# The first expert block's norm, router and choice of experts made inside the convolution's out-projection; token lists from bf16 broadcasts; small vectors on ScalarE's queue

**Trace summary.** The page is one execution under the profiler, slowest core; times in us unless marked ns, Lnnn a source line. Parts: engine busy times, 40 slices in busy tenths (PEclk is TensorE's granted clock), DMA queues, the critical chain, the costliest instruction groups (busy, mean ns, idle before and its releaser), DMA issues. The chain is left out here.

```text
span 2668.4 us, 30272 instructions
## 1 busy us (share of the span) xinstructions
PE 2373.0 (89%) x10377; PEld 1710.1 (64%) x10377; DVE 2049.9 (77%) x2546; ACT 1451.2 (54%) x1882; POOL 354.9 (13%) x304
## 2 busy tenths in 40 slices
PE   6999595799999999399997899999957999999990
PEld 3444285688888887354444667777656888888870
DVE  3999845799998887528999667774157999998875
ACT  2454631588888787216112444444315888887771
POOL 0888400100000000200121000000001000000002
PEclk9999797799999999699998899999957999999995
DMA  9200005799999998620002000000066999999985
GB/s 301 72 1 0 8 1 182 275 399 401 399 401 401 400 402 329 251 79 1 1 0 79 9 16 9 9 9 1 0 251 230 399 401 400 399 402 400 401 312 197
DMA packets 229091, 548.86 MB, mean 206 GB/s; under 512 B 15161, under 2 KB 31617, under 8 KB 228768
## 3 DMA queue, kind: packets, MB, share of 16 engines
q1 hardware_dynamic: 207648, 495.41, 49.2%
q0 software_dynamic: 13824, 50.34, 5.0%
q10 hardware_dynamic: 7536, 2.04, 0.4%
HBM read 497.42 MB, written 58.20 MB: 208 GB/s over the span
## 5 line engine op out<-in xcount | busy, mean ns | idle before, releaser
L1651 DVE TENSOR_TENSOR m_ring_low<-ring,m_hw 128x1024 fp32r<-128x1024 f32 x768 | 903.8, 1221 | 88.4 <-ACT m_hw L1318 73.8
L1318 ACT ACTIVATE m_hw<-ring 128x1024 fp32r<-128x1024 f32 x768 | 783.4, 1056 | 188.6 <-PE ps L93 99.8
L91 PE MATMUL ps<-m_hw,m_xhl 128*128 128x512 f32 x1024 | 408.3, 399 | 11.2 <-DVE m_xhl L1667 10.9
L92 PE MATMUL ps<-m_ring_low,m_xhl 128*128 128x512 f32 x1024 | 403.3, 394 | 0.0
L93 PE MATMUL ps<-m_hw,m_xhl 128*128 128x512 f32 x1024 | 401.0, 392 | 0.0
L91 PEld LDWEIGHTS ps<-m_hw,m_xhl 128*128 128x128 f32 x1024 | 193.7, 189 | 56.6 <-DVE m_xhl L1667 10.4
L334 PE MATMUL ps<-c_hnT,ring 128*128 128x512 f32 x512 | 223.2, 596 | 3.4 <-DVE c_hnT L379 3.4
L1264 POOL DMA_INDIRECT m_xg<-m_hr_dram,m_toku x64 | 78.3, 1224 | 1110.9 <-PE ps L1424 971.0
L793 PE MATMUL ps<-ring 128*128 128x512 f32 x512 | 223.4, 592 | 2.8 <-DVE a_score L999 2.8
L93 PEld LDWEIGHTS ps<-m_hw,m_xhl 128*128 128x128 f32 x1024 | 193.2, 189 | 43.6
L92 PEld LDWEIGHTS ps<-m_ring_low,m_xhl 128*128 128x128 f32 x1024 | 193.7, 189 | 39.4
(11 more groups left out here) (239 smaller groups left out, 3266.1 us busy)
## 6 DMA issues: line engine op xcount, KB each, us to landing
ring<-in_moe_w_gate_dram SPq DMA_DIRECT2D x64, 2048.0 KB, 18.4
ring<-in_moe_w_up_dram SPq DMA_DIRECT2D x64, 2048.0 KB, 19.0
ring<-in_moe_w_down_dram SPq DMA_DIRECT2D x64, 2048.0 KB, 18.5
y_dram<-m_hr SPq DMA_DIRECT2D x64, 512.0 KB, 15.5
ring<-in_conv_w_in_dram SPq DMA_DIRECT2D x16, 512.0 KB, 7.4
m_hr_dram<-m_hr SPq DMA_DIRECT2D x16, 512.0 KB, 2.9
ring<-in_attn_w_in_dram SPq DMA_DIRECT2D x4, 2048.0 KB, 22.3
y_dram<-in_x_dram SPq DMA_DIRECT2D x15, 512.0 KB, 18.8
```

The costliest lines, as they stand in the source:

```text
L91: pe.matmul(out, a_high, b_high, start=start, stop=False)
L92: pe.matmul(out, a_high, b_low, start=False, stop=False)
L1318: act.activation(hw[:, at % AHEAD, :], src, ACT.Copy).then_inc(high, 1)
L1651: dve.tensor_tensor(lowp(u, q), raw(u, q), hw[:, at % AHEAD, :].bitcast(F32), ALU.subtract).then_inc(low, 1)
```

**Starting point.**

| what | before |
| --- | --- |
| median of 3 runs (lowest to highest) | 2667.72 us (2665.27 to 2672.81) |
| the profiled execution's own time, its span | 2670.37 us, 2668.4 us |
| granted TensorE clock, mean | 0.936 of full |
| busy PE, VectorE, ScalarE, GpSimd | 89%, 77%, 54%, 13% |

**Task.**

```
for i in range(DEPTH):
    hn = rms_norm(h, mix_norm_g[i])
    mix = conformer_conv(hn, ...) if i == 0 else dsa_attention(hn, ...)
    h = h + mix
    h = h + hierarchical_moe(rms_norm(h, ffn_norm_g[i]), ...)
return rms_norm(h, final_norm_g)

def conformer_conv(h, w_in, b_in, w_dw, b_dw, ln_g, ln_b, w_out, b_out):
    a, gate = jnp.split(h @ w_in + b_in, 2, axis=-1)
    u = causal_depthwise_conv(a * jax.nn.sigmoid(gate), w_dw) + b_dw   # 31 taps
    return jax.nn.silu(layer_norm(u, ln_g, ln_b)) @ w_out + b_out

def hierarchical_moe(t, ...):
    g_logits = t @ w_group + b_group                 # 4 groups
    g_idx = argmax(g_logits); g_gate = softmax(g_logits)[g_idx]
    e_logits = (t @ w_router + b_router)[group g_idx]  # 8 experts of that group
    top_val, top_idx = lax.top_k(e_logits, 2)
    top_w = softmax(top_val) * g_gate
    # tokens sorted by expert into blocks of 128 rows; for each block of expert e:
    #   y = (silu(x @ w_gate[e]) * (x @ w_up[e])) @ w_down[e], weighted and added back
```

**Change tried.**

1. `conv_block`, start: all eight loads of `x` come first on SyncE's queue. The seven loads of small vectors, and the bias of the out-projection (`bout`), are issued by ScalarE. The norm's gain is turned on its own first; the other vectors are turned after tile 3. The bias is added to all of `h` on VectorE ahead of `glu(0)`.
2. `conv_block`, end: the router's weights are loaded during the taps. While TensorE runs the out-projection of tiles 4 to 7, each finished tile is squared, normed, stored to DRAM, turned, multiplied with the router (on TensorE between two halves of an output tile), and the choice of two experts is made on VectorE for tiles 0 to 3, 4 to 5 and 6 to 7 in turn.
3. `moe_block` of layer 0: it starts at the ranks. Lists are built by a few broadcast instructions of bf16 in place of 32 small float32 ones, token numbers as two bf16 parts, and the matmul of the lists is bf16 in place of float32. Expert 1's weights are loaded after the lists. The constants lie in the part of the ring that expert 1's gate weights take later.
4. Layer 1 runs the old `moe_block`, unchanged, as `moe_old`. One small scratch tile of the attention becomes a part of another.

The core of the diff; in the convolution:

```diff
+def choose_experts(dve, fr, logits, t0, t1, chain, chosen):
+
+
+
+    n = t1 - t0
+    ts = slice(t0, t1)
+    gmax, gp, m1, m2, p1 = (fr.small[:, q, ts] for q in (0, 1, 2, 3, 4))
+    lg, em, tmp = fr.lg[:, ts, :], fr.em[:, ts, :], fr.tmp[:, ts, :]
+    gl, gt = lg[:, :, 0:NG], tmp[:, :, 0:NG]
+
+    def bc(v, w):
+        return v.unsqueeze(2).to_broadcast([P, n, w])
+
+    def first_best(values, best, hit, pbest, w):
+
+        chain(dve.tensor_reduce(best, values, AX.X, ALU.max))
+        chain(dve.tensor_tensor(hit, values, bc(best, w), ALU.is_equal))
+        chain(dve.tensor_tensor(hit, hit, fr.pri[:, 0:w].unsqueeze(1).to_broadcast([P, n, w]), ALU.mult))
+        chain(dve.tensor_reduce(pbest, hit, AX.X, ALU.max))
+
+    chain(dve.tensor_tensor(lg, logits, fr.rbias.unsqueeze(1).to_broadcast([P, n, NR]), ALU.add))
+    first_best(gl, gmax, gt, gp, NG)
+    chain(dve.tensor_tensor(gt, gt, bc(gp, NG), ALU.is_equal))
+    chain(dve.tensor_scalar(gt, gt, NEG, -NEG, ALU.mult, ALU.add))
+    for t in range(n):
+        last = dve.tensor_tensor(em[:, t, :].rearrange("p (g n) -> p g n", g=NG),
+                                 lg[:, t, NG:NR].rearrange("p (g n) -> p g n", g=NG),
+                                 gt[:, t, :].unsqueeze(2).to_broadcast([P, NG, NPG]), ALU.add)
+    chain(last)
+    first_best(em, m1, tmp, p1, NE)
+    chain(dve.tensor_tensor(fr.oh[:, 0, ts, :], tmp, bc(p1, NE), ALU.is_equal))
+    chain(dve.scalar_tensor_tensor(em, fr.oh[:, 0, ts, :], -2 * NEG, em, ALU.mult, ALU.add))
+    first_best(em, m2, tmp, p1, NE)
+    chain(dve.tensor_tensor(fr.oh[:, 1, ts, :], tmp, bc(p1, NE), ALU.is_equal))
+    dve.tensor_tensor(fr.ohb[:, ts, :], fr.oh[:, 0, ts, :], fr.oh[:, 1, ts, :], ALU.add).then_inc(chosen, 1)
...
-            load_x(0)
-            for row, src in ((V_MIX, g.dram["mix_norm_g"]), (V_FFN, g.dram["ffn_norm_g"]), (V_BIN, g.dram["conv_b_in"]), (V_BDW, g.dram["conv_b_dw"]),
-                             (V_LNG, g.dram["conv_ln_g"]), (V_LNB, g.dram["conv_ln_b"])):
-                n = src.shape[0] * src.shape[1] // P
-                sp.dma_start(vrows[row:row + n, :], src.rearrange("l (r c) -> (l r) c", c=P)).then_inc(vec_loaded, 16)
-            sp.dma_start(wrows, g.dram["conv_w_dw"][0]).then_inc(vec_loaded, 16)
-            for i in range(1, T):
+            for i in range(T):
                 load_x(i)
...
-            sp.wait_ge(conv_done, KT)
-            sp.dma_start(bout, g.dram["conv_b_out"][0].partition_broadcast(P)).then_inc(bout_loaded, 16)
+            sp.wait_ge(unit_done, NU)
+            sp.dma_start(fr.wr[:, :, 0:NG], g.dram["moe_w_group"][0].rearrange("(k p) n -> p k n", p=P)).then_inc(route_loaded, 16)
+            sp.dma_start(fr.wr[:, :, NG:NR], g.dram["moe_w_router"][0].rearrange("(k p) n -> p k n", p=P)).then_inc(route_loaded, 16)
+            sp.dma_start(fr.gains, g.dram["ffn_norm_g"][0].partition_broadcast(P)).then_inc(route_loaded, 16)
+            sp.dma_start(fr.rbias[:, 0:NG], g.dram["moe_b_group"][0].partition_broadcast(P)).then_inc(route_loaded, 16)
+            sp.dma_start(fr.rbias[:, NG:NR], g.dram["moe_b_router"][0].partition_broadcast(P)).then_inc(route_loaded, 16)
+            for i in range(T):
+                sp.wait_ge(f_hr, i + 1)
+                sp.dma_start(g.hr_dram[0][i * P:(i + 1) * P, :], hr2[i % 2]).then_inc(f_stored[i % 2], 16)
             sp.wait_ge(fill, 16 * NOVER)
+            for u in range(2):
+                sp.wait_ge(f_stored[u], 16 * T // 2)
...
+            pool.wait_ge(unit_done, NU)
+            front_constants(pool, fr, fr_made)
...
+            def load_rows(row, src, arrived):
+                n = src.shape[0] * src.shape[1] // P
+                act.dma_start(vrows[row:row + n, :], src.rearrange("l (r c) -> (l r) c", c=P)).then_inc(arrived, 16)
+
+            load_rows(V_MIX, g.dram["mix_norm_g"], mix_loaded)
+            for row, src in ((V_FFN, g.dram["ffn_norm_g"]), (V_BIN, g.dram["conv_b_in"]), (V_BDW, g.dram["conv_b_dw"]),
+                             (V_LNG, g.dram["conv_ln_g"]), (V_LNB, g.dram["conv_ln_b"])):
+                load_rows(row, src, vec_loaded)
+            act.dma_start(wrows, g.dram["conv_w_dw"][0]).then_inc(vec_loaded, 16)
+            act.dma_start(bout, g.dram["conv_b_out"][0].partition_broadcast(P)).then_inc(bout_loaded, 16)
...
+
+            def square_out(i):
                 act.wait_ge(h_ready, i + 1)
-                if i == 0:
-                    act.wait_ge(act_high, T)
-                act.wait_ge(squared, T + i)
-                act.activation(sq, h[:, i, :], ACT.Square, accum_out=g.ssum[:, i:i + 1]).then_inc(squared, 1)
+                if i >= 1:
+                    act.wait_ge(f_squared, i)
+                act.activation(sq, h[:, i, :], ACT.Square, accum_out=g.ssum[:, i:i + 1]).then_inc(f_squared, 1)
+
+            def copy_turned(i):
+                act.wait_ge(f_turned, i + 1)
+                if i >= 2:
+                    act.wait_ge(routed, i - 1)
+                act.activation(hnT2[i % 2], f_ps, ACT.Copy).then_inc(f_hnT, 1)
+
+            act.wait_ge(act_high, T)
+            for i in range(T):
+                square_out(i)
+                act.wait_ge(f_meaned, i + 1)
+                act.activation(rms[:, i:i + 1], g.ssum[:, i:i + 1], ACT.Sqrt).then_inc(f_rooted, 1)
+                if i >= 1:
+                    copy_turned(i - 1)
+            copy_turned(T - 1)
 
...
             pe.wait_ge(made, 3)
+            pe.wait_ge(mix_loaded, 16)
+            pe.transpose(ps[:, 0, 0:V_FFN], vrows[0:V_FFN, :], ident[0:V_FFN, 0:V_FFN]).then_inc(vec_turned, 1)
             turn(0)
-            pe.wait_ge(vec_loaded, 16 * 7)
-            pe.transpose(ps[:, 0, 0:V_ROWS], vrows[:, :], ident[0:V_ROWS, 0:V_ROWS]).then_inc(vec_turned, 1)
-            for f in range(KT):
-                last = pe.transpose(ps[:, 1, 32 * f:32 * f + CW], wrows[:, f * P:(f + 1) * P], ident[0:CW, 0:CW])
-            last.then_inc(vec_turned, 1)
             for i in range(1, T // 2):
                 turn(i)
+            pe.wait_ge(vec_loaded, 16 * 6)
+            pe.transpose(ps[:, 2, 0:V_ROWS], vrows[:, :], ident[0:V_ROWS, 0:V_ROWS]).then_inc(vec_turned, 1)
+            for f in range(KT):
+                last = pe.transpose(ps[:, 3, 32 * f:32 * f + CW], wrows[:, f * P:(f + 1) * P], ident[0:CW, 0:CW])
+            last.then_inc(vec_turned, 1)
 
...
-            pe.wait_ge(vec_ready, 2)
+            pe.wait_ge(vec_ready, 1)
...
+                if n == 1:
+                    pe.wait_ge(vec_ready, 3)
...
-            for i in range(T):
-                pe.wait_ge(act_low, i + 1)
-                if i >= 2:
-                    pe.wait_ge(h_ready, i - 1)
-                for b in range(2):
-                    for k in range(KT):
-                        last = split_product(pe, ps[:, OUT[i % 2][b], :], c_high[:, k, i * P:(i + 1) * P], c_low[:, k, i * P:(i + 1) * P],
-                                             wout_high[:, k, b * HALF:(b + 1) * HALF], wout_low[:, k, b * HALF:(b + 1) * HALF],
-                                             k == 0, k == KT - 1)
-                last.then_inc(out_done, 1)
+
+            def output(i, b):
+                if b == 0:
+                    pe.wait_ge(act_low, i + 1)
+                    if i >= 2:
+                        pe.wait_ge(h_ready, i - 1)
+                for k in range(KT):
+                    last = split_product(pe, ps[:, OUT[i % 2][b], :], c_high[:, k, i * P:(i + 1) * P], c_low[:, k, i * P:(i + 1) * P],
+                                         wout_high[:, k, b * HALF:(b + 1) * HALF], wout_low[:, k, b * HALF:(b + 1) * HALF],
+                                         k == 0, k == KT - 1)
+                if b == 1:
+                    last.then_inc(out_done, 1)
+
+            def turn_out(i):
+                pe.wait_ge(f_hr, i + 1)
+                if i >= 1:
+                    pe.wait_ge(f_hnT, i)
+                for k in range(KT):
+                    last = pe.transpose(f_ps[:, k, :], hr2[i % 2][:, k * P:(k + 1) * P], ident[:, :])
+                last.then_inc(f_turned, 1)
+
+            def route(i):
+                pe.wait_ge(f_hnT, i + 1)
+                for k in range(KT):
+                    last = pe.matmul(logits[:, i, :], hnT2[i % 2][:, k, :], fr.wr[:, k, :], start=(k == 0), stop=(k == KT - 1))
+                last.then_inc(routed, 1)
+
+            for i in range(4):
+                output(i, 0)
+                output(i, 1)
+            pe.wait_ge(route_loaded, 16 * 5)
+            turn_out(0)
+            output(4, 0)
+            turn_out(1)
+            route(0)
+            output(4, 1)
+            turn_out(2)
+            route(1)
+            output(5, 0)
+            turn_out(3)
+            route(2)
+            output(5, 1)
+            turn_out(4)
+            route(3)
+            output(6, 0)
+            route(4)
+            output(6, 1)
+            turn_out(5)
+            output(7, 0)
+            route(5)
```

(174 more changed lines are left out.)

448 lines of the change are left out of this document (444 added, 4 removed).

**Effect.** New time over old: 0.9934, so faster.

The changed kernel takes 2643.32 us in the median of 20 runs, the kernel before, run beside it, 2666.05 us, also of 20. The ratio of the two is 0.9934 (95% interval 0.9915 to 0.9953), which is 17.6 us less, 12.5 to 22.7 by the interval. The difference of the two medians, 22.7 us, stands at the edge of that, because the times of both kernels fall in two groups some 15 us apart: before 7 runs with a mean of 2654.4 us and 13 of 2669.0; after 11 of 2639.3 us and 9 of 2655.9. Group against group the change takes 15.1 and 13.1 us off; the rest is how often each group came up. The profiled execution of the changed kernel (2662.07 us, span 2660.0 us) and that of the kernel before are both of the upper group.

What follows compares the result with a forecast made beforehand. Two serial stretches, router work behind the out-projection and the late x tiles, bound the loops' start; lists 17 us sooner (sum 49 instead of 66.0) and taps about 10 us sooner, together 27 us, gave 2641 us, range 2630 to 2654.

Steps and rivals of the forecast that it cites:

- Two serial stretches set the start of the loops: Start of the long loops: set by the 66.0 us from last residual to lists and by x's second tile arriving at 14.34 us.
- At the start about 10 us: Convolution start: x tiles without vectors between, first normed tile near 7 us instead of 17.23, taps begin about 10 us sooner.
- 18 us of turns and router products on TensorE between output matmuls: Out-projection: seven turns of 1.07 us and six router products of 1.87 us add about 18 us of TensorE.
- feared wait of 3 us at each insertion: Out-projection: 13 insertions each make TensorE wait some 3 us, 39 us in all, giving 2680 us; slower by over 0.3% 0.02.
- 13.6 us from the last residual to the last choice: Behind the last output tile: its residual through product about 8.6 us, and the choice for two tiles 5 us.
- Barrier and ranks, slots, bf16 lists and the end under VectorE's small instructions: Choice to lists: 3, 5.5 and 4.5 us, then 4.6 us of VectorE work covering a list matmul of about 2.
- The loop behind them starts with the same distances: Expert loop after the lists: starts with unchanged distances, since expert 1's weights stream while expert 0 is computed.

**Why the prediction came out as it did.**

The prediction had 27 us less, at 2641 us. The median measured is 2643.3 us, but that it came so near is partly luck: the ratio with its interval says 17.6 us less (12.5 to 22.7). The times of both kernels fall into two groups some 15 us apart, and group against group the change takes off 15.1 us in the lower (faster) and 13.1 in the upper; the changed kernel only fell into the lower one more often (11 of 20 runs, before 7 of 20). Three terms were too good.

The main cause of what was gained: the token lists, for which all experts wait, are ready 16.9 us sooner (464.35 instead of 481.21 us; 21.6 us sooner in another trace of the same code up to there), by serial work that was taken away, and not by the overlap that the change is named for, as it was built. With all router work put back behind the last output tile, everything else as changed, the kernel took 2640.3 us in the lower group of its runs against 2639.3, and the lists were ready at 461.2 us. The pieces: the order of the loads at the start 5.5 us (with the small vectors back on the queue of x the taps began at 65.78 us, as before, instead of 60.30, and the lower group rose by 4.4 us); the bf16 lists 6.3 us (with float32 lists, and the router work behind the last output tile, it was 59.6 us from the last residual to the lists instead of 53.3, and 5.5 us more in the lower group, on another chip); and the first scaling of a normed tile 6.5 us nearer to the last residual (4.2 us instead of 10.7). Of these 6.5 us, 3.1 were shown to be the loads of the router (issued late, VectorE waited 3.09 us for them). The rest was not run by itself: constants and ScalarE's square-root table no longer come behind the barrier of the block, and that this is the cause is argued from the traces. These sum to 18.3 us; about 3 are given back at the first gather of rows.

- Two serial stretches set the start of the loops: held. With the small vectors back, the taps came 6.2 us and the lists 6.6 us later than in the other trace of the same code, and of the 16.9 us that the lists gained 13.0 were left at the attention block.
- "At the start about 10 us": this step failed. It took 10 us from the arrival of x and forgot that the first unit of the convolution's in-projection needs weights that come behind x on the same queue. x came 7.6 us sooner, TensorE then waited 3.66 us for them; 5.5 us were left.
- 18 us of turns and router products on TensorE between output matmuls: held within 2 us, 16.8 us in one trace, 19.8 us in the other (last residual less its time before, corrected by the taps' start). The turns and products took 1.04 and 1.87 us as summed. The feared wait of 3 us at each insertion came once, for 1.71 us.
- 13.6 us from the last residual to the last choice: failed, it was 18.8 us. The choice took 4.9 us for 5; residual, square, norm, turn, copy and product took 13.95 us for 8.6. The copy of tile 6 stands behind the root of tile 7 on ScalarE, TensorE idles 3.83 us with nothing else to do and makes the next groups at half clock, 3.63 us for a product of 1.87. With the copy moved ahead, the logits came 2.8 us sooner after the last residual. The last turn and product still took 1.97 and 3.63 us there, 2.7 us more than the 1.04 and 1.87 of full clock, which is about what was still missing.
- Barrier and ranks, slots, bf16 lists and the end under VectorE's small instructions, 3, 5.5, 4.5 and 4.6 us: 2.6, 5.3, 4.4 and 3.8 us, and the list matmul took 1.44 us for an estimated 2. This is the part that was right in each term.
- "The loop behind them starts with the same distances": failed by 3.3 us. The gather of expert 0's rows now shares the DMA engines with 6 MB of weights for expert 1, 8.3 us from issue to landing instead of 5.1 (medians of the first gathers). With these weights held back until it had landed, the first split of gathered rows was 3.0 us sooner.

The sum also counted the overlap as a gain without asking what the stretch would be without it. It put 18 us of insertions in front of the last residual. Behind the last residual the interleaved order saved 18.5 us (18.8 us to the end of the choice, against 37.3 with all router work behind it), and so as built gave nothing. TensorE does the same turns and products either way, and the serial pipeline needs only 2.6 us a tile at full clock. The rows of the kernel before, 24.6 us for eight tiles, could have been asked that. With the copy moved ahead of the next square the overlap did pay: 2634.2 us in the lower group, 6 us below the serial order.

The Trainium skill, in DMA: Bandwidth & Descriptors, section Issuing engines are not separate DMA queues, states that issuing on several engines only saves the issuing sequencer's time. The traces differ here: the seven issues moved take 2.7 us of SyncE, and the first normed tile came 7.6 us sooner. The traces of the two kernels show the moved loads in a queue of their own (q10 beside q1), and the second tile of x no longer behind them. The same page's section Queues, rings and completion order says that each DMA engine serves the queue rows in turn, and with that these numbers agree.

**What to carry to other kernels.**

Before overlapping a serial stretch, ask how long it would be if its loads, constants and tables were simply ready; here that, shorter lists and the loads at the start were the whole gain, and the interleaving of two engines' orders added waits of its own that ate what it saved. Taking one such wait away made it worth 4 to 6 us. In an in-order queue look for an instruction whose input has long been there but which stands behind one that waits for the critical chain. And when a barrier comes sooner, look at which transfers now meet: the small gather that everybody waits for must not be issued beside megabytes that nobody needs yet.

**What the runs showed of the hardware.**

The two groups of times are two courses of TensorE's clock over one short stretch of layer 1, whose code no run changed. The router's pipeline there (eight turns, eight router products of 36 columns each, after 12 us without a matmul) is seen at half clock from its second product on in the traces of the upper group, and near full clock in the others. Windows of the kernel before, upper group:

```profile
1950.00:1970.00 20.00, 20.00 (x97) 19.96 (x96) 10.75 (x9) 1.28 (x1) 0.00 (x0) 0.50 0.38 145
```

and of the run with the router behind the last output tile, lower group, the same stage:

```profile
1934.00:1954.00 20.00, 16.50 (x151) 16.39 (x150) 15.81 (x29) 1.51 (x2) 0.00 (x0) 0.92 0.74 269
```

From its first turn to its last product the stage takes 39.1 us in the kernel before and 40.1 us in the changed one, and 23.8 us in that run: some 15 us, as much as the groups are apart. From the first stores of normed rows to the first final store layer 1 takes 682.9 us in the kernel before and 686.2 in the changed one, both profiled in the upper group, and 666.6 to 669.9 us in five of the six experiments. The sixth, with the loads late, took 667.3 us there and had its slow pipeline in layer 0. The stretch stays at half clock while TensorE is busy without a gap, for 35 us in layer 0 of the run with late loads: 34.58 of 35.00 us busy at a granted clock of 0.50. The Trainium skill, in TensorE: Matmul & The Clock Gate, section What's actually happening, says that the default is throttled and activity releases it, to one of two levels. The rows agree with the two levels; they do not with the release, as the same turns and products, back to back, were let to full clock in one execution and not in another.

What decides it stays open. In the two runs seen in layer 0 the stretch began after a longer pause where it stayed slow (8.68 us without a matmul against 5.62), but in layer 1 the pause was the same, 12.1 to 12.3 us, in both courses. There the first product ran as at full clock in every trace, and the rows part at the pause behind it. The kernel before:

```profile
1946.32 1.96 PE L1435 MATMUL ps<-m_spare,m_hnT 128*128 128x36 f32 x16
1948.90 1.40 PE L1424 MATMUL ps<-ident,m_hr 128*128 128x128 f32 x8 [0.62 <-DVE m_hr L1561]
1950.09 3.58 PE L1435 MATMUL ps<-m_spare,m_hnT 128*128 128x36 f32 x16
```

The run with the router behind the last output tile:

```profile
1930.13 1.99 PE L2197 MATMUL ps<-m_spare,m_hnT 128*128 128x36 f32 x16
1932.54 1.09 PE L2186 MATMUL ps<-ident,m_hr 128*128 128x128 f32 x8 [0.42 <-DVE m_hr L2323]
1933.68 1.98 PE L2197 MATMUL ps<-m_spare,m_hnT 128*128 128x36 f32 x16
```

This pause is 0.62 and 1.12 us in the two traces that then fell to half clock, and 0.54 us or less in the six that did not. Two slow traces do not show whether it is a cause; no run changed it.
